# Causal convolution of layers 1 to 3 moved from TensorE to DVE, and the start of the program put in another order

**Trace summary.** The page is one execution under the profiler, slowest core; times in us unless marked ns, Lnnn a source line. Parts: engine busy times, 40 slices in busy tenths (PEclk is TensorE's granted clock), DMA queues, the critical chain, the costliest instruction groups (busy, mean ns, idle before and its releaser), DMA issues.

```text
span 3077.8 us, 48080 instructions; the slowest of 8 cores (3062.7 to 3077.8 us)
## 1 busy us (share of the span) xinstructions
PE 2887.5 (94%) x14859; PEld 1376.0 (45%) x15154; DVE 1684.3 (55%) x3994; ACT 1047.3 (34%) x1744; POOL 796.5 (26%) x1378
## 2 busy tenths in 40 slices
PE   4589989969999999999999999999999999999996
PEld 2334444424444444444444444444444444444442
DVE  0345465554655655565656655566555655567436
ACT  4333433333432433325332343424343243322111
POOL 2232412323231233214141142412332131411001
PEclk8789999989999999999999999999999999999998
DMA  9358979875757466656666556575566556645652
GB/s 203 54 80 119 147 110 151 124 132 83 111 76 117 71 100 102 94 91 97 96 97 94 96 86 98 81 113 83 97 97 96 96 97 97 97 69 107 112 76 75
DMA packets 284367, 309.44 MB, mean 101 GB/s; under 512 B 12216, under 2 KB 275032, under 8 KB 284120
## 3 DMA queue, kind: packets, MB, share of 16 engines
q0 software_dynamic: 272512, 269.04, 59.5%
q1 hardware_dynamic: 11608, 37.31, 4.2%
HBM read 566.71 MB, written 8.65 MB: 187 GB/s over the span
## 4 chain that ended last, share of the span: by engine, by line
PE 79%; DMA 9%; DVE 4%; issue 4%; POOL 2%; ACT 1%; DVEq 0%; POOLq 0%; ACTq 0%; SPq 0%
PE PS L862 26%; PE PS L871 24%; PE PS L758 11%; PE PS L845 7%; DMA MR<-w_in 7%; PE PS L788 2%; PE PS L800 2%; DMA FR<-w_ff 2%; POOL DG L614 2%; PE PS L854 2%; PE PS L745 1%; DVE LST L1186 1%; DVE XF L1201 1%; DVE WS L1078 1%; PE PS L834 0%
## 5 line engine op out<-in xcount | busy, mean ns | idle before, releaser
L871 PE MATMUL PS<-FR,H 128*128 128x512 bf16 x4007 | 917.8, 380 | 12.6 <-DMA FR<-w_ff 5.7
L862 PE MATMUL PS<-XB,FR 128*128 128x512 bf16 x4000 | 905.6, 379 | 10.9 <-DMA FR<-w_ff 6.0
L862 PEld LDWEIGHTS PS<-XB,FR 128*128 128x128 bf16 x4096 | 397.8, 98 | 475.6 <-issue 8.1
L871 PEld LDWEIGHTS PS<-FR,H 128*128 128x128 bf16 x4096 | 396.5, 98 | 476.0 <-issue 17.5
L758 PE MATMUL PS<-XB,MR 128*128 128x512 bf16 x1988 | 484.1, 390 | 45.8 <-DMA MR<-w_in 42.2
L1210 DVE TENSOR_TENSOR H<-H 128x512 bf16<-128x512 bf16 x512 | 214.5, 425 | 472.3 <-ACT H L1000 464.7
L1223 DVE TENSOR_TENSOR XF<-XF,PS 128x512 f32<-128x512 f32 x384 | 258.3, 685 | 295.3 <-PE PS L871 294.5
L1000 ACT ACTIVATE H<-PS 128x512 bf16<-128x512 f32 x512 | 291.1, 600 | 373.9 <-PE PS L862 370.0
L614 POOL TENSOR_SCALAR DG<-IDENTB,WCVT 128x128 bf16<-128x128 bf16 x512 | 332.0, 661 | 0.3 <-issue 0.3
L758 PEld LDWEIGHTS PS<-XB,MR 128*128 128x128 bf16 x2048 | 197.0, 100 | 277.1 <-issue 71.6
L902 ACT ACTIVATE XH<-XF 128x1024 bf16<-128x1024 f32 x112 | 118.3, 1056 | 499.4 <-DVE XF L1204 499.2
(11 more groups left out here) (124 smaller groups left out, 2441.8 us busy)
## 6 DMA issues: line engine op xcount, KB each, us to landing
FR<-w_ff POOLq DMA_DIRECT2D x144, 1024.0 KB, 10.3
MR<-w_in POOLq DMA_DIRECT2D x80, 1024.0 KB, 10.1
MR<-w_out POOLq DMA_DIRECT2D x32, 1024.0 KB, 12.1
LNG<-ln_g SPq DMA_DIRECT2D x19, 512.0 KB, 4.6
LNB<-ln_b SPq DMA_DIRECT2D x19, 512.0 KB, 5.8
XF<-x SPq DMA_DIRECT2D x16, 512.0 KB, 15.6
y<-XF SPq DMA_DIRECT2D x16, 512.0 KB, 2.7
WP<-w_pool POOLq DMA_DIRECT2D x4, 128.0 KB, 8.0
```

The lines of the kernel that those rows point to most:

```text
L862: ins = e.matmul(ps[:, :], lhsT=W[:, k, (j % 4) * 128:(j % 4 + 1) * 128], rhs=XB[:, k, tok], start=k == 0, stop=k == 7)
L871: ins = e.matmul(ps[:, :], lhsT=H[:, j, p:p + 128], rhs=W[:, j, :], start=j == 0, stop=j == 7)
```

**Timings so far.**

- time before, median of 3 runs: 3077.74 us
- profiled execution: its own time / span of its slowest core: 3078.96 us / 3077.8 us
- spans of the 8 cores: 3062.7 to 3077.8 us
- PE busy: 2887.5 us (94%)
- DVE busy: 1684.3 us (55%)
- ACT busy: 1047.3 us (34%)
- POOL busy: 796.5 us (26%)
- PE in the chain that ended last: 79% of the span, DMA 9%, DVE 4%
- mean granted TensorE clock of the 8 cores: 0.977 to 0.981

**Reference program.**

```python
def causal_conv(x, w):                 # x: (B, S, 1024), w: (4, 1024)
    S = x.shape[1]
    xp = jnp.pad(x, ((0, 0), (CONV_WIDTH - 1, 0), (0, 0)))
    y = w[0] * xp[:, 0:S]
    for j in range(1, CONV_WIDTH):
        y = y + w[j] * xp[:, j:j + S]
    return y

def hybrid_mixer(x, w_in, b_gate, w_conv, hn_g, w_pool, pool_scale, w_out):
    u = x @ w_in
    qk = jax.nn.silu(causal_conv(u[..., OFF_Q:OFF_V], w_conv)).astype(jnp.float32)
    ...
    h = mlstm_chunkwise(q, k, v, i_pre, f_pre).reshape(B, S, N_MLSTM_HEADS, HEAD_DIM)
    ...
    y_m = (jax.nn.sigmoid(u[..., OFF_O:OFF_P].astype(jnp.float32)) * h).astype(x.dtype)
    y_p = multiscale_pool(u[..., OFF_P:D_IN], w_pool, pool_scale)
    return jnp.concatenate([y_m, y_p], axis=-1) @ w_out

def reference(x, ...):
    for l in range(DEPTH):
        mix = hybrid_mixer(x, w_in[l], b_gate[l], w_conv[l], hn_g[l], w_pool[l], pool_scale[l], w_out[l])
        x = layer_norm(ALPHA * x + mix, ln1_g[l], ln1_b[l])
        x = layer_norm(ALPHA * x + jnp.square(jax.nn.relu(x @ w_ff1[l])) @ w_ff2[l], ln2_g[l], ln2_b[l])
    return x
```

**Patch.** In layer 0 the convolution stays on TensorE. In layers 1 to 3 ACT reads the projected tile from PSUM a second time, scaled by the weights of tap 3, into an f32 sum CA; three scalar_tensor_tensor passes of DVE add the taps 0 to 2 from UQ, and ACT takes SiLU of CA (new steps `dconv` and `silu`, several steps after their projection). The two CA buffers are the space of DG and of WS, which pooling and the gates use, so these wait for the SiLUs. The diagonals on POOL are gone in these layers, and a bank of `proj` is free when CA is written.

Lead-in: the five w_in tiles of the first segment are loaded first, three of them into FR slots, and w_ff tiles follow when those are used; segments 1 to 3 of x are requested only after the first gate step; the casts of x move from ACT to DVE with two buffers; in the first segment pooling stands between the convolutions. In every segment the gate steps gt1 to gt3 are spread between the convolutions and `oo`, `dc` stand before `ht`. The norms' statistics run one chunk ahead, and the row loads of gamma and beta are split, gamma's being asked for one pass earlier. The scheduler's model gets fixed arrival times and these waits.

```diff
+DVE_FROM = 1
+ROWS_US = 7.0
+GT_AT = (1, 2, 4)
+X_AT = (13.0, 46.0, 56.0, 66.0)
+M_AT = (15.0, 20.0, 32.0, 38.0, 26.0)
...
+    first = (l, s) == (0, 0)
+    add(("gate", 0), ("o", 0), ("o", 1), ("o", 2), ("o", 3), ("proj", 0), ("proj", 1), ("gt0", 0))
     for t in range(8):
         if 0 < t < 7:
             add(("proj", t + 1))
-        add(("conv", t))
-        if t == 0:
-            add(("gt3", 0))
-    add(("ktr", 0), ("v", 0), ("s", 0), ("pool", 0))
+        if l < DVE_FROM:
+            add(("conv", t))
+        else:
+            add(("dconv", t), ("silu", t))
+        if t in GT_AT:
+            add(("gt%d" % (GT_AT.index(t) + 1), 0))
+        if first and t % 2 == 0:
+            add(("pool", t // 2))
+        if first and t % 2 == 1:
+            add(("pmap", t // 2))
+    add(("ktr", 0), ("v", 0), ("s", 0))
+    if not first:
+        add(("pool", 0))
     for c in range(4):
         if c < 3:
             add(("ktr", c + 1), ("v", c + 1))
+        add(("oo", c), ("dc", c))
         if c:
             add(("ht", c - 1))
-        add(("oo", c), ("dc", c))
         if c < 3:
-            add(("s", c + 1), ("pool", c + 1))
-        add(("hn", c), ("pmap", c))
+            add(("s", c + 1))
+            if not first:
+                add(("pool", c + 1))
+        add(("hn", c))
+        if not first:
+            add(("pmap", c))
...
+        if c == 0:
+            w.append(Want("lns%d" % which, l, s, 0, -1))
+        if c < 3:
+            w.append(Want("lns%d" % which, l, s, c + 1, -1))
+        w.append(Want("lna%d" % which, l, s, c, -2 if last else -1))
...
+    if k == "proj" and l >= DVE_FROM:
+        last = [("dconv", l, s, i - 2, "DVE")] if i >= 2 else []
+        return [("POOL", 0.4, last, 0), ("ACT", 1.35, ["PE"] + last, 1), ("POOL", 0.4, ["ACT"], 0)]
+    if k == "dconv":
+        return [("DVE", 2.4, [("proj", l, s, i, "ACT"), ("proj", l, s, i, "POOL")], 0)]
+    if k == "silu":
+        return [("ACT", 1.9 if i == 0 else 0.6, [("dconv", l, s, i, "DVE")], 0)]
...
+        n = s * 4 + i - 2
+        return [("DVE", 1.1, [("tr0", 0, n // 4, n % 4, "PE")] if n >= 0 else [], 0)]
...
+def m_slot(i):
+
+    if i < 5:
+        return (("m", 0), ("m", 1), ("f", 0), ("f", 2), ("f", 1))[i]
+    return "m", (i + 1) % MRING
+
+
+def m_use(i):
+
+    return 0 if i < 5 else (i - 5) // MRING + 1
+
+
+def m_next(x):
+
+    return "f" if (x.l, x.s) == (0, 0) and (x.kind, x.i) in (("proj", 7), ("v", 3), ("pool", 3)) else "m"
...
+        if t is not None and x.kind == "cast0":
+            t = max(t, X_AT[x.s])
+        if t is not None and x.kind in ("lna1", "lna2") and rows not in (None, (x.kind, x.l)):
+            if rows_i < 3:
+                return None
+            t = max(t, rows_used + ROWS_US)
+        return t
...
-                    bank_free[bk] = free[eng] + 2.5
+                    bank_free[bk] = math.inf
         if x.kind == "hn":
             ob = [bk for st in reversed(steps[-60:]) if st.kind == "oo" and st.i == x.i for bk, u in st.banks][:2]
             for bk in ob:
-                bank_free[bk] = max(bank_free[bk], free["ACT"])
+                bank_free[bk] = free["ACT"]
...
-        DG = [sb(f"DG{i}", [128, 4, 128], BF16) for i in range(2)]
+        CA0 = sb("CA0", [128, 512], F32)
+        DG = [CA0[:, 256 * i:256 * i + 256].bitcast(BF16).rearrange("p (a c) -> p a c", c=128) for i in range(2)]
         PB = [sb(f"PB{i}", [128, 528], BF16) for i in range(2)]
         WS = sb("WS", [128, 512], F32)
         G8 = WS[0:8, :]
+        CA = [CA0[:, :], WS[:, :]]
...
+            fill_m(0)
             fill_gw(0)
-            while nm < MRING:
+            for nm in (1, 4, 2, 3):
                 fill_m(nm)
-                nm += 1
-            fill_wp(0)
-            while nf < FRING:
-                fill_f(nf)
-                nf += 1
+            nm = 5
...
-                    for j in range(4):
-                        c = l * 32 + j * 8 + t
-                        ins = e.tensor_scalar(out=DG[t % 2][:, j, :], in0=IDENTB[:, :], scalar1=WCVT[:, c:c + 1], scalar2=None, op0=ALU.mult)
-                    ins.then_inc(pool_dg, 1)
+                    if l < DVE_FROM:
+                        for j in range(4):
+                            c = l * 32 + j * 8 + t
+                            ins = e.tensor_scalar(out=DG[t % 2][:, j, :], in0=IDENTB[:, :], scalar1=WCVT[:, c:c + 1], scalar2=None, op0=ALU.mult)
+                        ins.then_inc(pool_dg, 1)
...
+                    if g == 0:
+                        for xs in range(1, NSEG):
+                            load_x(xs)
+                        q.wait_ge(consts_made, 22)
+                        load_g(0)
+                        load_b(0)
...
+                        q.wait_ge(dve_ap[w], 2 * n + 1)
+                        load_g(r + 1)
                         q.wait_ge(dve_ap[w], 2 * n + 2)
-                        load_rows(r + 1)
+                        load_b(r + 1)
...
-                if kind == "cast0":
-                    n = g * 4 + i
-                    q.wait_ge(x_landed[s], 16 * 4)
-                    if n:
-                        done(q, "tr0", 0, (n - 1) // 4, (n - 1) % 4)
-                    e.activation(out=XH[0][:, :], in_=XF[:, n, :], func=AF.Identity).then_inc(act_xh[0], 1)
-                elif kind in ("lna1", "lna2"):
...
+                    if l >= DVE_FROM:
+                        c = l * 32 + 24 + i
+                        if l == DVE_FROM and s == 0:
+                            done(q, "conv", l - 1, 3, 7)
+                        q.wait_ge(act_silu, n - 1)
+                        q.wait_ge(dve_df, g * 4)
+                        q.wait_ge(g8_stored, 16 * (g + 1))
+                        e.activation(out=CA[i % 2], in_=ps[:, :], func=AF.Identity, scale=WCVT[:, c:c + 1]).then_inc(act_ca, 1)
+                elif kind == "silu":
+                    n = g * 8 + i
+                    done(q, "oo", *prior(l, s), 3)
+                    q.wait_ge(dve_cv, 3 * (n - 32 * DVE_FROM) + 3)
+                    dst = QT if i < 4 else KT
+                    e.activation(out=dst[:, i % 4, :], in_=CA[i % 2], func=AF.Silu).then_inc(act_silu, 1)
...
+                if kind == "cast0":
+                    n = g * 4 + i
+                    q.wait_ge(x_landed[s], 16 * 4)
+                    if n >= 2:
+                        done(q, "tr0", 0, (n - 2) // 4, (n - 2) % 4)
+                    e.tensor_copy(out=XH[n % 2][:, :], in_=XF[:, n, :]).then_inc(dve_xh0, 1)
...
+                elif kind == "dconv":
+                    n = g * 8 + i
+                    m = n - 32 * DVE_FROM
+                    q.wait_ge(act_uq, n + 1)
+                    q.wait_ge(pool_uqh, n + 1)
+                    q.wait_ge(act_ca, m + 1)
+                    for j in range(3):
+                        c = l * 32 + j * 8 + i
+                        q.wait_ge(dve_cv, 3 * m + j)
+                        e.scalar_tensor_tensor(out=CA[i % 2], in0=UQ[i % 2][:, j:j + 512], scalar=WCVT[:, c:c + 1], in1=CA[i % 2],
+                                               op0=ALU.mult, op1=ALU.add).then_inc(dve_cv, 1)
```

More of the change, by code:

```diff
@@ L51, in add @@
             w.append(Want(kind, l, s, i, -1))
-    add(("gate", 0), ("o", 0), ("o", 1), ("o", 2), ("o", 3), ("gt0", 0), ("proj", 0), ("gt1", 0), ("proj", 1), ("gt2", 0))
+    first = (l, s) == (0, 0)
+    add(("gate", 0), ("o", 0), ("o", 1), ("o", 2), ("o", 3), ("proj", 0), ("proj", 1), ("gt0", 0))
     for t in range(8):
@@ L81, in norm_stream @@
             continue
-        w += [Want("lns%d" % which, l, s, c, -1), Want("lna%d" % which, l, s, c, -2 if last else -1)]
+        if c == 0:
[3 more added lines that the diff above has]
+        w.append(Want("lna%d" % which, l, s, c, -2 if last else -1))
         if not last:
@@ L97, in mlp_stream @@
     return w
-N_BANKS = {"gt2": 2, "oo": 2, "dc": 2, "gt0": 0, "hn": 0, "cast0": 0, "lns1": 0, "lna1": 0, "lns2": 0, "lna2": 0}
+N_BANKS = {"dconv": 0, "silu": 0, "gt2": 2, "oo": 2, "dc": 2, "gt0": 0, "hn": 0, "cast0": 0, "lns1": 0, "lna1": 0, "lns2": 0, "lna2": 0}
 U = 0.2139
@@ L111, in parts @@
     if k == "gate":
-        return [("ACT", 0.67, ["PE"], 1), ("SP", 5.0, ["ACT"], 0)]
+        return [("ACT", 0.67, ["PE"], 1), ("SP", 8.5, ["ACT"], 0)]
     if k == "o":
@@ L156, in parts @@
     if k == "cast0":
-        return [("ACT", 1.1, [], 0)]
+        n = s * 4 + i - 2
+        return [("DVE", 1.1, [("tr0", 0, n // 4, n % 4, "PE")] if n >= 0 else [], 0)]
     if k in ("tr0", "tr1", "tr2"):
@@ L180, in needs @@
     if k in ("ktr", "s"):
-        return [("conv", l, s, 7, "ACT")]
+        return [("conv" if l < DVE_FROM else "silu", l, s, 7, "ACT")]
     if k == "oo":
@@ L190, in needs @@
     if k == "tr0":
-        return [("cast0", l, s, i, "ACT")]
+        return [("cast0", l, s, i, "DVE")]
     if k in ("tr1", "tr2"):
@@ L238, in schedule @@
     end, steps = {}, []
-    landed = {"f": [12.0 + 8.0 * i for i in range(FRING)], "m": [12.0, 20.0]}
```

(100 more changed lines are left out.)

**Outcome.** The edit saved 3.0% of the run time.

The kernel takes 2983.48 us (median of 4 runs) against 3076.57 us before: ratio 0.9695, 95% interval 0.968 to 0.9711, some 93 us less.

What follows compares the result with a forecast made beforehand. The prediction took TensorE to bound the kernel where the convolution changes, and waits to bound the lead-in. Its sum was 3078 - 90 + 10 - 20 - 5 = 2973 us; it predicted 2970 us, range 2935 to 3012.

Steps and rivals of the forecast that it cites:

- The forecast's bound: From 783 to 2980 us: TensorE idle only 23 of 2197 us, so work taken from its queue returns almost one for one.
- 90 us less, 10 back: Layers 1 to 3: dropping 384 convolution matmuls (87 to 99 us) saves 90 us, of which 10 are lost again.
- Relu evictions queued behind slower engines: Where the convolution changes: relu evictions wait behind slower engines, the reason given for taking 10 us back.
- The way to the other side: Chained passes delay DVE's evictions, static order misfits, lead-in gains nothing: about 3065 us; within 2% 0.10, slower 0.02.
- MLP matmuls stand ready to fill it: Mixer's chain, some 3 us longer per tile: TensorE was to fill that time with MLP matmuls.
- The lead-in some 20 us: Lead-in: w_in before w_ff, two alternating XH buffers on DVE and pooling amid the convolution return some 20 us.
- 5 for the norm rows: From 200 to 783 us: split norm-row loads save perhaps 5 of 23.6 us that transposes wait for XH.
- The waits named for the lead-in: Up to 240 us TensorE waits 30.8 us for w_in, 23.6 for ACT's casts of x, 14.6 for HN.

**Why the prediction was right, and which of its terms were not.**

The time, 2983 us, lies within the forecast 2935 to 3012 us and 13 us from the 2970 us predicted, and the direction was right. The sum was not made of the parts that it named, and that they came out near it is luck. Adding the parts of the change one after the other on the chip gives:

| kernel | us | ratio to before |
|---|---|---|
| before | 3075 to 3079 | 1 |
| + new order of the mixer's and norms' steps | 3051.1 | 0.9913 |
| + DVE convolution in layers 1 to 3 | 2995.0 | 0.9728 |
| + lead-in and split row loads (the whole change) | 2983.5 | 0.9695 |

**The main cause: matmuls taken from a full TensorE, in an order that lets them go.** With the new order in both kernels, the convolution on DVE is worth 3051.1 - 2995.0 = 56 us, the largest single part; taken out of the whole change, it costs 57 us (3040.1 against 2983.5). The forecast's bound, a full TensorE in the middle of the kernel, was read rightly: from 783 to 2280 us it was idle for 9.6 us of 1497 on core 4 before and 17.2 after, and in the kernels with the new order 319 fewer matmuls (69 us at 0.216 us) shortened the stretch of layers 1 to 3 up to the last MLP block by 63.5 us.

**"90 us less, 10 back" for the convolution: mis-sized, 80 forecast, 56 measured.** A matmul of 512 columns is worth 0.216 us from start to start, not the 0.226 to 0.257 of busy time per recorded matmul, so the gross is 83 us, not 87 to 99. And 27 us, not 10, came back. They came back not in the middle, where 240 of the 288 passes run, but mostly in one stretch, layer 0's MLP with the first mixers of layer 1: 14 us of matmuls less and still 6 us longer, with more waits for a w_ff tile, for H (the relu's output) and for XH (the normed activations in bf16). The time of the passes isn't the cause (next paragraph); whether the static order or ACT's added work is was not isolated.

**"Relu evictions queued behind slower engines", the forecast's reason for the 10 us: not so for DVE.** With DVE's three passes cut from 0.750 to 0.283 us each, in the same order, some 134 of their 216 us were gone and the kernel took 2985.6 us: no gain. ACT's added evictions stayed and were not tested.

**The way to the other side was real, and far larger than priced.** The forecast gave a misfitting static order about 3065 us. With the DVE convolution put alone into the kernel before, the kernel took 3242 us, 5.2% slower. The forecast took the mixer's longer chain to cost little because "MLP matmuls stand ready to fill it"; that step failed here: the scheduler filled the longer chain by alternating the two layer norms, gamma and beta were loaded 48 times in place of 19 into their one buffer each, and TensorE waited 196.9 us for normed activations (16.6 before on that core). With oo and dc (the attention's output and the update of its state) ahead of ht (the transposes of the chunk before), the gate steps spread, the norms' statistics a chunk ahead and the PSUM banks held longer in the scheduler's model, they are loaded 16 times, the wait is 6.2 us and the time 2995 us. So the part of the change that the forecast gave no term of its own decides the sign of the rest: the convolution is worth minus 56 us in the new order and plus 160 in the old.

**No term for the order: 27 us missed.** Alone it brings 3051 us. It is also what brings the norms' XH waits down (16.6 to 3.7 us on core 4). By luck it makes up for the shortfall of the convolution's term (24 us), which is why the total came out near.

**"The lead-in some 20 us", and 5 for the norm rows: 11 measured** for both together (2995.0 to 2983.5; ratios 0.9728 and 0.9695). The lead-in has all of it: the first relu of the MLP starts at 205.0 us on core 4 without it and at 189.8 with it, 15.2 us earlier. The rest of the program, where the split row loads are, is 3.6 us longer, and the wait for the norms' XH is 6.2 us without and 6.4 with them, so there is no sign of the 5 us. The waits named for the lead-in did shrink (for w_in from 42.2 to 9.8 us over the span, for the casts of x from 23.6 to 2.2), but the load of w_pool had been put behind five w_in tiles, and pooling had been moved ahead to 42 us: TensorE stood still for 36.0 us till it landed, and the granted clock of that stretch was 0.56. (In the kernel before, the load landed at some 54 us, and nothing read it before 118 us.) With that 128 KB load requested right behind the first w_in tile and the gate weights the kernel takes 2953 us, 30 us less, and the first relu starts at 158.8 us. The forecast saw the new order of loads and of pooling in the diff and didn't set the one against the other. The Trainium skill, "DMA: Bandwidth & Descriptors", section "Two DMAs through the same engine are not ordered", says that within one queue of one engine descriptors start in order; by that rule a small load waits behind the large ones ahead of it, and the trace agrees: 68.7 us to landing behind five tiles, 49.6 behind two (kernel before), 18.0 behind one.

**What to carry to other kernels.**

In a kernel with a static order, a change of one step's engine changes the whole interleave, so read from the built order, before timing, how often a shared single buffer (here gamma and beta) has to be reloaded. With few reloads, matmuls taken off the full TensorE paid 63.5 of their 69 us in the middle of the kernel; with 48 in place of 19, the same change cost 160 us. And when a consumer is moved ahead, look where its operand stands in the DMA queue: 128 KB in the wrong place cost 30 us here.

**What was not expected of the hardware.**

The DVE pass with a bf16 and an f32 source and f32 out took 0.750 us, while f32 passes of the same size with one bf16 or PSUM operand took 0.681 to 0.688. Cut to 64 columns it took 0.283 us, so a column costs 1.04 ns, and by that line 1024 columns would take some 1.28 us (an estimate from these two); the norm's passes over 1024 columns took 1.278 to 1.287 us. These, like the convolution's, take their scalar from a tile, one value a partition, and the faster ones have a constant for it; no run changes that alone, so it is not shown as the cause.

In the kernel after, the granted clock was 0.56 in the stretch of 42 to 78 us, in which TensorE was idle. It was still 0.53, near the lower of its two levels (1.2 GHz), in the first 3 us in which TensorE worked again, and 1.00 from 81 to 87 us:

```profile
42.00:78.00 36.00, 0.04 (x2) 0.00 (x0) 3.65 (x13) 2.98 (x6) 6.27 (x12) 0.56 1.04 237
78.00:81.00 3.00, 2.93 (x8) 1.13 (x9) 0.00 (x0) 0.69 (x1) 0.00 (x0) 0.53 0.26 43
81.00:87.00 6.00, 6.00 (x30) 2.59 (x28) 1.50 (x5) 5.10 (x8) 1.26 (x3) 1.00 0.44 64
```
